# The output product of the convolution mixer: three products of split operands in place of one f32 product

## The edit

The output product takes three fp32r products per output half and feature tile, from `c_hi`, `c_lo` and the split weight chunks. ScalarE splits `c.out0` and `c.out1` ahead of its last convolution work, `c.out2` after the first table load, and `c.out3` behind the SiLU of token tile 0; it also copies each pair of feature tiles to `c_hi`. VectorE writes the rests of `c.out0` and `c.out1` ahead of the shared tap sum and ahead of the variance, `c_lo` pair by pair, and the rests of `c.out2` and `c.out3` between token tiles 0 and 1. TensorE waits for the first token tile pair by pair, and for the whole of the second.

```diff
--- before.py
+++ after.py
@@ -224,8 +224,8 @@
     chunks = weight_plan(A)
     chunk_at = {c[0]: i for i, c in enumerate(chunks)}
     ring_at = slots_of([c[0] for c in chunks], RING, 0)
-    hi_at = slots_of([c[0] for c in chunks if c[0][:3] in ("w1.", "w2.", "w3.") or c[0][:5] == "s.out"],
-                     HI_SLOTS, 2, [("s.out0", 2)])
+    hi_at = slots_of([c[0] for c in chunks if c[0][:3] in ("w1.", "w2.", "w3.") or c[0][:5] in ("s.out", "c.out")],
+                     HI_SLOTS, 2, [("s.out0", 2), ("c.out0", 2)])
     rows_at = {r[0]: i for i, r in enumerate(row_plan(A))}
     ctx = ExitStack()
     with ctx:
@@ -3079,6 +3079,7 @@
         c_diag = area(11904, 15, P)
         c_prod = area(13824, 8, S)
         c_odd_pool = c_odd
+        c_hi, c_lo = over("c_hi", "arena", 2048, KD, S), over("c_lo", "arena", 4352, KD, S)
         c_sums = acc[:, 1, :].rearrange("p (a b) -> p a b", a=2)
         PE_TAP, SHARED, POOL_TAPS, DVE_TAPS = 6, 7, (1, 3), (0, 2, 4, 5)
         POOL_SHARE = 18
@@ -3127,8 +3128,8 @@
                     i = mm(o[:, 0:P], ones_d, c_sq[:, k, tokens_of(t)], k == 0, k == KD - 1)
                 i.then_inc(pe_steps, TE.step(f"tile c.var{t}"))
             keep_active(acc[:, 3, :], 12)
-            pe_out(n, [f"c.out{c}" for c in range(4)], lambda k: c_acc[:, k, :], "ffn12",
-                   lambda k: pe.wait_ge(act_steps, count_of(f"c silu 0.{k}")), lambda: pe.wait_ge(act_steps, count_of(f"c silu 1.{KD - 1}")))
+            pe_out(n, [f"c.out{c}" for c in range(4)], None, "ffn12", lambda k: pe.wait_ge(dve_steps, count_of(f"c lo 0.{k // 2}")),
+                   lambda: pe.wait_ge(dve_steps, count_of("c lo 1.3")), lhs_split=(c_hi, c_lo))
 
         def tap_of(f, k):
 
@@ -3185,6 +3186,8 @@
                 act.wait_ge(pe_steps, count_of(f"tap used {k - 15}"))
                 act.activation(c_diag[:, k % 15, :], ident[:, :], ACT.Copy, scale=tap_of(PE_TAP, k)).then_inc(act_steps, AC.step(f"tap {k}"))
             act_products(len(POOL_TAPS), SHARED, CV_TAPS - 15, POOL_SHARE)
+            act_split("c.out0")
+            act_split("c.out1")
             act.wait_ge(pe_steps, count_of(f"tap used {CV_TAPS - 1}"))
             act.activation(c_acc[:, PE_TAP, :], acc[:, 0, 0:S], ACT.Identity, bias=col[:, COL_DWB + PE_TAP:COL_DWB + PE_TAP + 1]).then_inc(
                 act_steps, AC.step(f"taps {PE_TAP}"))
@@ -3194,6 +3197,7 @@
                     v = slice(4 * half, 4 * half + 4)
                     act.activation(c_sq[:, v, tokens_of(t)], c_tile(t)[:, v, :], ACT.Square).then_inc(act_steps, AC.step(f"var terms {t}.{half}"))
             act.sqrt(stat[:, 38:39], ident[:, 0:1]).then_inc(act_steps, AC.step())
+            act_split("c.out2")
             for t in range(TT):
                 act.wait_ge(dve_steps, count_of(f"var c{t}"))
                 act.sqrt(c_rstd[:, tokens_of(t)], c_rstd[:, tokens_of(t)]).then_inc(act_steps, AC.step(f"std c{t}"))
@@ -3203,6 +3207,12 @@
                     act.wait_ge(dve_steps, count_of(f"normed c{t}.{k // 4}"))
                     act.activation(c_tile(t)[:, k, :], c_tile(t)[:, k, :], ACT.Silu, bias=col[:, COL_LNB + k:COL_LNB + k + 1],
                                    scale=col[:, COL_LNG + k:COL_LNG + k + 1]).then_inc(act_steps, AC.step(f"c silu {t}.{k}"))
+                    if k % 2:
+                        v = slice(k - 1, k + 1)
+                        act.wait_ge(act_steps, AC.n)
+                        act.copy(c_hi[:, v, tokens_of(t)], c_tile(t)[:, v, :]).then_inc(act_steps, AC.step(f"c hi {t}.{k // 2}"))
+                if t == 0:
+                    act_split("c.out3")
             for name in ffn_chunks(1, 2)[:2]:
                 act_split(name)
             act_boundary(n, "ffn12", out_half, 1.0, lambda t: f"c out {t}", c_sq[:, 0:4, :].rearrange("p a b -> p (a b)"))
@@ -3256,6 +3266,7 @@
             dve.wait_ge(dve_steps, VE.n)
             dve.tensor_tensor(rest, rest, c_sums[:, 1, :], ALU.add).then_inc(dve_steps, VE.step())
             dve.wait_ge(dve_steps, VE.n)
+            dve_split("c.out0")
             dve.wait_ge(pool_steps, count_of(f"share {SHARED}"))
             dve.tensor_tensor(c_acc[:, SHARED, :], c_acc[:, SHARED, :], rest, ALU.add).then_inc(dve_steps, VE.step(f"taps {SHARED}"))
             dve.wait_ge(dve_steps, VE.n)
@@ -3266,6 +3277,7 @@
                     dve.tensor_tensor(v, v, o[:, tokens_of(t)].unsqueeze(1).to_broadcast([P, 4, P]), ALU.subtract).then_inc(
                         dve_steps, VE.step(f"centred {t}.{half}"))
             found["read c.mean"] = (VE.who, VE.n)
+            dve_split("c.out1")
             for t in range(TT):
                 o = tile_of(VE, f"c.var{t}")
                 dve.tensor_scalar(c_rstd[:, tokens_of(t)], o[:, 0:P], RMS_EPS, None, ALU.add).then_inc(dve_steps, VE.step(f"read c.var{t}"))
@@ -3278,6 +3290,14 @@
                     v = c_tile(t)[:, 4 * half:4 * half + 4, :]
                     dve.tensor_tensor(v, v, c_rstd[:, tokens_of(t)].unsqueeze(1).to_broadcast([P, 4, P]), ALU.mult).then_inc(
                         dve_steps, VE.step(f"normed c{t}.{half}"))
+                for pair in range(KD // 2):
+                    v = slice(2 * pair, 2 * pair + 2)
+                    dve.wait_ge(act_steps, count_of(f"c hi {t}.{pair}"))
+                    dve.tensor_tensor(c_lo[:, v, tokens_of(t)], c_tile(t)[:, v, :], c_hi[:, v, tokens_of(t)].bitcast(F32),
+                                      ALU.subtract).then_inc(dve_steps, VE.step(f"c lo {t}.{pair}"))
+                if t == 0:
+                    dve_split("c.out2")
+                    dve_split("c.out3")
             for name in ffn_chunks(1, 2)[:2]:
                 dve_split(name)
```

## What the kernel has to compute

```python
def conv_mixer(h, w_in, b_in, dw, dw_b, ln_g, ln_b, w_out, b_out):
    z = h @ w_in + b_in
    a, g = jnp.split(z, 2, axis=-1)
    z = a * jax.nn.sigmoid(g)
    z = lax.conv_general_dilated(z, dw[:, None, :].astype(z.dtype), window_strides=(1,),
                                 padding=[(CONV_W - 1, 0)],            # CONV_W = 31
                                 dimension_numbers=('NWC', 'WIO', 'NWC'),
                                 feature_group_count=D_MODEL) + dw_b
    z = jax.nn.silu(layernorm(z, ln_g, ln_b))
    return z @ w_out + b_out                                           # this product is changed

# around it, in second_block (layer 1):
h = rmsnorm(x, norm_pre[i, 1]); h = conv_mixer(h, ...)
x = x + rmsnorm(h, norm_post[i, 1])
h = swiglu(rmsnorm(x, norm_pre[i, 2]), ffn_w1[i, 1], ffn_w3[i, 1], ffn_w2[i, 1])
```

## Baseline

| what | before |
|---|---|
| median of 3 runs | 2664.16 us |
| profiled execution | 2658.03 us, span 2656.3 us, granted TensorE clock 0.976 |
| TensorE / VectorE / ScalarE busy over the span | 91% / 63% / 35% |
| the plain f32 output product | 2426.94 to 2454.61 us of the span, with eight transposes (0.87 us) in it |
| its instructions, 2340 to 2480 us | x64 records for 32 matmuls, 27.9 us busy |
| last waits before it | VectorE for POOL (1.81 us, then L3260 at 2416.49), the mean, the variance, roots |
| first SiLU of token tile 0 | 2426.41 us |
| transposes of token tile 0 for the next block | 2451.22 us |
| bias row of token tile 1 on VectorE (L3287) | 2455.62 us |
| split of one 1 MB chunk (128x2048) | 1.90 us on ScalarE, 2.29 us on VectorE |
| fp32r matmul in the S5 output product | 128x512, 394 to 410 ns each, overlapping |

### Its profile

How to read it: one execution, slowest core, us unless ns; L and a number is a source line. 1 busy time by engine, 2 the same in 40 slices (tenths; PEclk the granted TensorE clock), 3 DMA queues, 4 the chain that set the end, 5 groups by cost and what they waited for, 6 DMA issues and landing times.

```text
span 2656.3 us, 28058 instructions
## 1 busy us (share of the span) xinstructions
PE 2417.7 (91%) x9612; PEld 1572.0 (59%) x9612; DVE 1684.3 (63%) x3403; ACT 933.7 (35%) x1809; POOL 1113.2 (42%) x1240
## 2 busy tenths in 40 slices
PE   9998897878997899998887788999999999999998
PEld 8865442323633465454232236888978878886787
DVE  4667666767767677575776746558755455476553
ACT  3412222122232214212222134447754354356543
POOL 0037776766666666667777760005400000043000
PEclk9999999999999999999989999999999999999999
DMA  8479999999999999999999995554155555452553
GB/s 267 139 278 377 407 409 409 405 406 409 388 408 384 409 403 409 400 404 404 409 405 409 408 401 184 184 172 128 65 169 173 189 182 190 158 174 82 163 173 124
DMA packets 319936, 774.13 MB, mean 291 GB/s; under 512 B 23332, under 2 KB 166644, under 8 KB 319796
## 3 DMA queue, kind: packets, MB, share of 16 engines
q0 software_dynamic: 149536, 543.65, 51.9%
q1 hardware_dynamic: 169008, 228.18, 25.6%
q10 hardware_dynamic: 1252, 0.50, 0.1%
HBM read 771.20 MB, written 1.05 MB: 291 GB/s over the span
## 4 chain that ended last, share of the span: by engine, by line
PE 52%; DMA 19%; DVE 14%; POOL 8%; issue 5%; ACT 2%; SPq 0%; DVEq 0%; ACTq 0%; POOLq 0%
PE ps L342 33%; PE acc L342 18%; DMA arena<-in_peer_u,arena 12%; POOL arena L1800 7%; DMA arena<-in_peer_v,arena 6%; DVE arena L1688 4%; DVE arena L1570 2%; DVE arena L1568 2%; DVE arena L1577 1%; PE ps L2348 1%; DVE arena L1646 1%; DVE arena L1650 0%; DVE arena L1652 0%; PE ps L2235 0%; DMA ring<-in_w_out 0%
## 5 line engine op out<-in xcount | busy, mean ns | idle before, releaser
L342 PE MATMUL acc<-arena 128*128 128x512 f32 (+2 forms) x1678 | 766.5, 599 | 165.5 <-DMA arena<-in_peer_v,arena 92.0
L342 PEld LDWEIGHTS acc<-arena 128*128 128x128 f32 x1678 | 309.3, 198 | 594.2 <-issue 475.2
L1688 DVE CUSTOM_DVE_ANT_0 arena<-arena,acc 128x1024 f32<-128x1024 f32 x384 | 458.1, 1219 | 288.1 <-DMA arena<-in_peer_u,arena 284.1
L1800 POOL DMA_INDIRECT arena<-in_peer_u,arena x512 | 485.4, 948 | 302.3 <-DVE arena L1688 105.0
L1800 POOL DMA_INDIRECT arena<-in_peer_v,arena x512 | 490.0, 957 | 203.7 <-issue 119.8
L372 DVE TENSOR_TENSOR lo_ring<-ring,hi_ring 128x2048 fp32r<-128x2048 f32 x136 | 310.3, 2291 | 166.2 <-ACT hi_ring L364 162.7
L342 PE MATMUL ps<-arena 128*128 128x512 f32 (+7 forms) x720 | 280.2, 534 | 34.2 <-ACT arena L1544 18.6
L342 PE MATMUL ps<-hi_ring,x_hi 128*128 128x512 f32 x704 | 287.9, 409 | 9.3 <-DVE k_mem L2460 5.6
L364 ACT CAST hi_ring<-ring 128x2048 fp32r<-128x2048 f32 x136 | 258.4, 1913 | 71.3 <-DMA ring<-in_ffn_w 71.3
L342 PE MATMUL ps<-lo_ring,x_hi 128*128 128x512 f32 x704 | 280.1, 398 | 0.0
L342 PE MATMUL ps<-hi_ring,x_lo 128*128 128x512 f32 x704 | 277.6, 394 | 0.0
(11 more groups left out here) (450 smaller groups left out, 2987.4 us busy)
## 6 DMA issues: line engine op xcount, KB each, us to landing
ring<-in_ffn_w SPq DMA_DIRECT2D x132, 1024.0 KB, 5.5
ring<-in_peer_w_q SPq DMA_DIRECT2D x15, 1024.0 KB, 16.6
ring<-in_mlstm_w_in SPq DMA_DIRECT2D x12, 1024.0 KB, 5.3
ring<-in_w_out SPq DMA_DIRECT2D x12, 1024.0 KB, 9.3
arena<-in_peer_u,arena POOLq DMA_INDIRECT x512, 11.4
arena<-in_peer_v,arena POOLq DMA_INDIRECT x512, 11.4
ring<-in_cv_w_in SPq DMA_DIRECT2D x8, 1024.0 KB, 5.8
ring<-in_rglru_w_in SPq DMA_DIRECT2D x8, 768.0 KB, 10.1
```

Of the source, the lines that this page charges most:

```text
L342: return pe.matmul(o, l, r, start=first, stop=last)
L1688: dve.tensor_tensor_reduce(r, r, x_row(i, t), 1.0, 0.0, ALU.mult, ALU.add, dots[b][:, k:k + 1]).then_inc(dve_steps, VE.step(f"u used {g}"))
L1800: pool.indirect_dma_start(ring_[:, g % slots, :], None, table, bass.IndirectOffsetOnAxis(ix[J % 4][:, k:k + 1].bitcast(U32), 0), element_o ...
```

## On the chip

Change in run time: +0.20%.

The changed kernel takes 2667.52 us (median of 18 runs, 2663.25 to 2671.27), the kernel before 2663.24 us (18 runs beside them, 2657.05 to 2665.82). The ratio is 1.0020, with a 95% interval of 1.0013 to 1.0026: slower by 4.3 us in the medians, by 3.5 to 6.9 us by the interval.

What follows compares the result with a forecast made beforehand. TensorE bounds the stretch before; after, operand chains on ScalarE and VectorE turn its 6.5 us gain into two idle gaps, making the next block 5 us later: 2669.0 us, between 2661 and 2674.

Steps and rivals of the forecast that it cites:

- The product saves 6.5 us on TensorE: Output product on TensorE: 96 split products, one every 0.22 us, take about 21.3 us against 27.7 us, 6.5 us less.
- The rest of the first chunk delays the shared tap sum by 0.5 us: VectorE ahead of the shared tap sum: writing the rest of c.out0 delays that sum by about 0.5 us.
- The first product starts late, since a pair of SiLUs, a high copy and a rest come first: Output product's start: ScalarE's SiLU pair and copy 1.3 us, VectorE's rest 0.4 us; start near 2428.8 instead of 2426.94.
- VectorE splits two chunks before token tile 1 may be normalized: VectorE between token tiles: c.out2 and c.out3 splits 4.5 us, ScalarE starts tile 1 near 2438.9, TensorE idle 2440 to 2444.4.
- The transposes wait for the residual of tile 0, behind two more splits: Behind the output product: two feed-forward splits precede tile 0's post-norm; residual moves 2445.8 to 2455.5, transposes 2451.2 to 2455.5.
- The sum: End of the stretch: bias row of tile 1 moves from 2455.6 to about 2461, the next block 5 us later.
- The way to the other side: Whole stretch: VectorE's queue limits less, only the 2 us late start counts against 6.5 us: 2659.5 us; faster 0.08.

## Looking back

### Why the prediction was right, and where its terms were off

The forecast was 2669.0 us, slower by about 5 us, on the ground that the product gets shorter on TensorE and the operand work in the queues of VectorE and ScalarE takes that back. The kernel takes 2667.5 us, against 2663.2 us of the kernel before in the same runs. The chances given with it, 0.47 for slower and 0.45 for the same, all but left the direction open.

**The main cause** is the splitting of the four weight chunks: VectorE writes three of their rests, each 2.3 us, at places where the next stage waits for it. With all four splits left out, on ScalarE and VectorE, the stretch from GpSimd's last addition to the next block's first gating is 54.0 us; with them it is 61.1 us; before the change it was 55.2 us. Two places carry most of it. With the rest of the first chunk alone left out the stretch is 58.1 us, with the rests of the third and fourth, which stand between the two token tiles, it is 57.7 us. In traces of kernels that are alike up to the first SiLU that point differs by up to 1.1 us; without these differences the first place is worth 1.9 to 3.0 us and the second 2.8 us. For the third and fourth rest it is their place in the queue and not their amount: with all the work kept and only both tiles' normalizations moved ahead of them the stretch is 57.6 us, 2.9 us less behind the first SiLU. That kernel takes 1.0007 of the time before (0.9997 to 1.0016) in place of 1.0020 (1.0013 to 1.0026); the two intervals just overlap.

The weight splits are not the whole of the loss. Without any of them the stretch is only 1.2 us below the kernel before, and 5.3 us were saved on TensorE: 1.3 us go into the later first product, 2.0 us into the row of products (about 1.6 us of it since the first ones run at a granted clock of 0.57), and 0.9 us behind it, where TensorE now reaches the transposes just as the residual of tile 0 is ready.

Step by step:

- *The product saves 6.5 us on TensorE.* Right in kind, too large: split products start every 0.234 us at the full clock and not every 0.22 us, so 96 take 22.4 us against 27.7 us, 5.3 us less. The forecast had divided 60 us by 270 matmuls, and 20 of these are 128x128 transposes. In the trace after, the row from the first product to the last takes 29.5 us all the same: 22.4 us of products, 0.9 us of transposes, 2.0 and 2.0 us of waiting for VectorE, 1.6 us because the first eleven products take 4.2 us in place of 2.6 us, most of them at the lower clock, and 0.6 us of rest.
- *The rest of the first chunk delays the shared tap sum by 0.5 us.* This term was mis-sized most. The tap sum comes 1.85 us later and the first SiLU 2.8 us. The 0.5 us are what is left of a subtraction of 2.3 us when VectorE's wait of 1.81 us is taken off; but the subtraction also held up GpSimd's own final addition, for which VectorE waits there: it took 2.65 us in place of 0.72 us. With that subtraction left out the addition took 0.72 us and the first SiLU came 3.0 us earlier, 1.9 us of it by the addition. Of the other 1.1 us, 0.5 us are the two matmuls of the mean, which took 1.22 us in place of 0.70 us at a granted clock of 0.50; in one of the kernels that still write this rest they took 0.70 us, so this part is not a steady cost of the change.
- *The first product starts late, since a pair of SiLUs, a high copy and a rest come first.* From first SiLU to first product the forecast comes to 1.9 us, and 1.90 us were measured; in the kernel before it was 0.62 us.
- *VectorE splits two chunks before token tile 1 may be normalized.* From tile 0's first SiLU to tile 1's the forecast comes to 12.0 us, and 11.4 us were measured. This is the mechanism as predicted. TensorE's wait between the tiles was 2.0 us and not 4.4 us: about 0.6 us because the second tile came sooner, 1.6 us because the first products ran mostly at half the clock and so filled more of the gap. The lost clock cost nothing there: with the first rest alone left out they ran at 1.00, the wait was 3.4 us, and the second tile's first product came 15.0 us behind the first in both. (There the clock was low at the second tile's first products instead, 0.53 over 3.4 us, and the length from the first SiLU to the first gating stayed at 47.7 us.)
- *The transposes wait for the residual of tile 0, behind two more splits.* The wait was there, 2.0 us in place of the 3.5 us forecast, but it was not a cause of its own. With these two splits moved behind the residual, the residual came 7 us earlier (5.9 us behind the first SiLU), and the part from the first SiLU to the first gating became 0.7 us shorter: the splits then held up the operands made from the transposes. The ratio stayed at 1.0019.
- *The sum.* The bias row of tile 1 was to come 5.4 us later and came 6.0 us later in the trace; 2.8 us of it lie ahead of the first SiLU, where 0.5 us were forecast, and 3.1 us behind it, where about 4.9 us were. Two terms were off in opposite directions, and the total was closer than its parts. That the forecast of 2669.0 us is only 1.5 us off is in this respect luck.
- *The way to the other side*, a time of 2659.5 us if VectorE's queue were less of a limit: not even without any weight split did the kernel get there. It then took 0.9998 of the time before (0.9989 to 1.0007).

The positions come from one trace per kernel, and the runs alone separate the variants only in part; their intervals, turned into us, hold the differences of the traces in each case. No kernel was tried in which TensorE is kept busy up to its first product, so what the lower clock costs where no wait follows is read from the rows alone.

### What to carry to other kernels

A cheaper matmul is paid for by the engines that prepare its operands: before exchanging one f32 product for split ones, follow VectorE's and ScalarE's queues from the last operand to the next stage, and put weight splits where those queues are idle, not between the work of two tiles that feed TensorE. Where the product stands right behind a serial chain (normalization, activation), a saving of 20% on TensorE can vanish in a later start and a lower clock. An idle gap of TensorE is a symptom; taking away the wait that ends it helps only if the engine it waited for has nothing else to do for the next stage.

### What the hardware showed unexpectedly

VectorE and GpSimd hold each other up. GpSimd's final 128x256 addition took 2.65 us in the four of the seven traced kernels that have VectorE's 128x2048 subtraction beside it, and 0.72 us in the three that do not. In the changed kernel the subtraction starts at 2417.25 us, while GpSimd's addition before the final one runs until 2418.12 us, and takes 3.02 us in place of its usual 2.28 us: 0.74 us longer, beside 0.87 us that GpSimd still had to run. The final addition starts at 2418.19 us and ends at 2420.84 us: 1.93 us longer, beside 2.08 us that the subtraction still had to run. A subtraction of one column took 0.65 and 0.94 us beside such an addition and 0.16 us elsewhere, and both times it ended within 0.02 us of the addition's end. With all four splits left out:

```profile
2411.41 5.52 POOL L3182 TENSOR_TENSOR arena<-arena 128x256 f32<-128x256 f32 x8
2416.00 0.94 DVE L380 TENSOR_TENSOR lo_ring<-ring,hi_ring 128x1 fp32r<-128x1 f32 x1
```

The Trainium skill, "SBUF — State Buffer", section "SBUF: two separate sides", says that VectorE and GpSimd share a pair of ports as an exclusive lock: of a VectorE instruction with two SBUF inputs and a GpSimd instruction that reads SBUF, the one that starts first holds the pair for its whole instruction, and the other "fully blocks". The trace agrees: both instructions have two SBUF inputs, and each was long by nearly what the other still had to run.

Split products started every 0.43 us at a granted clock of 0.50 (2434.5 to 2437.4 us of the changed kernel's trace) and every 0.234 us at 1.00. The Trainium skill, "TensorE: Matmul & The Clock Gate", section "Wait — 56ns, not 53.3ns?", gives 426.7 and 215.7 ns between starts for back-to-back matmuls of 512 columns. This trace agrees at the lower level and is 8% above it at the full one.

The length of the idle time alone did not tell whether the clock fell. The first products ran at a granted clock of 0.57 after a wait of 2.69 us with all weight splits left out, and at 1.00 after a wait of 3.77 us with only the first rest left out. With the third and fourth rests left out the wait was 3.58 us; the first six products ran at 1.00 (2432.0 to 2433.5 us), and only then the clock was 0.50 for 3.4 us, with TensorE busy all the time. The first row is from the kernel without the first rest, the second from the one without the third and fourth, across the fall:

```profile
2434.10:2438.10 4.00, 3.91 (x17) 3.26 (x18) 1.68 (x4) 3.90 (x9) 0.00 (x0) 1.00 0.00 0
...
2432.00:2436.00 4.00, 3.97 (x12) 3.22 (x13) 1.35 (x4) 3.90 (x9) 0.00 (x0) 0.69 0.00 0
```
